# An fp32 decoder layer on eight cores: tensor starts at multiples of 512 bytes, and every sixth feed-forward low part made by GpSimd

## What was changed

The large tensors are allocated behind all the small ones and a padding tensor, so that they begin at multiples of 512 bytes in each partition; no tensor changes its size. In the feed-forward layer the tiles 5, 11, 17, ... 65 of 66 (11 tiles, the last one of the kernel among them) have their low part made by POOL; `split_ready` and the semaphores that count the low parts follow `by_pool`.

```diff
 def by_pool(n):
 
-    return n <= T_V[0] + 1
+    return n <= T_V[0] + 1 or n >= T_FF and (n - T_FF) % 6 == 5
...
-        ident = sb("ident", [P, P])
-        ident_r = sb("ident_r", [P, P], R32)
-        mask_r = sb("mask_r", [P, P], R32)
-        ones = sb("ones", [P, P])
         eps = sb("eps", [P, 1])
         par = sb("par", [P, N_PARAM])
         stat = sb("stat", [P, 3, N_BLOCKS])
         out_stat = sb("out_stat", [P, 3])
         xstat = sb("xstat", [P, 5, XH])
+        c_sig = sb("c_sig", [P, NC_TOK])
+        u_pad = sb("u_pad", [P, 2, NC_TOK])
+        a_c = sb("a_c", [P, NA_TOK])
+        a_pad = sb("a_pad", [P, NA_TOK])
+        nmax = sb("nmax", [P, 2])
+        prob_sum = sb("prob_sum", [P, 2])
+        rsum = sb("rsum", [P, 2])
+        sb("to_512", [P, 88])
+        ident = sb("ident", [P, P])
+        ident_r = sb("ident_r", [P, P], R32)
+        mask_r = sb("mask_r", [P, P], R32)
+        ones = sb("ones", [P, P])
         w_raw = sb("w_raw", [P, RAW, T])
         w_hi = sb("w_hi", [P, SPLIT, T], R32)
         w_lo = sb("w_lo", [P, SPLIT, T], R32)
         o_t = sb("o_t", [P, KD, 2, P], R32)
-        c_sig = sb("c_sig", [P, NC_TOK])
-        u_pad = sb("u_pad", [P, 2, NC_TOK])
         u_acc = sb("u_acc", [P, KD, P])
         u_odd = sb("u_odd", [P, P])
-        a_c = sb("a_c", [P, NA_TOK])
-        a_pad = sb("a_pad", [P, NA_TOK])
...
-        nmax = sb("nmax", [P, 2])
-        prob_sum = sb("prob_sum", [P, 2])
-        rsum = sb("rsum", [P, 2])
```

## The program it belongs to

```python
def hybrid_mixer(h, ...):
    z = jnp.einsum("btd,de->bte", h, w_in)           # q, k, v, convolution and gate inputs
    # short gated convolution, forgetting attention, 31-tap convolution; merged by gates
    return jnp.einsum("btd,de->bte", merged, w_o)

def swiglu_ffn(h, w_gate_up, w_down):
    g, u = jnp.split(jnp.einsum("btd,df->btf", h, w_gate_up), 2, axis=-1)
    return jnp.einsum("btf,fd->btd", jax.nn.silu(g) * u, w_down)

x = x + hybrid_mixer(rms_norm(x, mix_norm[l]), ...)
x = x + memory_cross_attention(rms_norm(x, xattn_norm[l]), mem_n, ...)
x = x + swiglu_ffn(rms_norm(x, ffn_norm[l]), w_gate_up[l], w_down[l])
return rms_norm(x, final_norm)                       # all float32; D_MODEL 1024, D_FF 2816
```

## The kernel as it stood

| | before |
|---|---|
| time, median of 3 runs | 590.58 us (590.57 to 590.95) |
| the profiled execution's own time | 591.03 us |
| its span, slowest core (core 2) | 589.2 us; the cores 587.1 to 589.2 us |
| TensorE (PE) busy | 572.2 us, 97% |
| DVE busy | 469.0 us, 80% |
| ScalarE (ACT) busy | 336.4 us, 57% |
| POOL busy | 36.2 us, 6% |
| mean DMA rate | 206 GB/s |

### Profiler output for the unedited kernel

The page is one execution under the profiler, slowest core; times in us unless marked ns, Lnnn a source line. Parts: engine busy times, 40 slices in busy tenths (PEclk is TensorE's granted clock), DMA queues, the critical chain, the costliest instruction groups (busy, mean ns, idle before and its releaser), DMA issues.

```text
span 589.2 us, 9382 instructions; the slowest of 8 cores (587.1 to 589.2 us)
## 1 busy us (share of the span) xinstructions
PE 572.2 (97%) x3704; PEld 499.9 (85%) x3704; DVE 469.0 (80%) x744; ACT 336.4 (57%) x425; POOL 36.2 (6%) x62
## 2 busy tenths in 40 slices
PE   7799999999999999999999999999899999999995
PEld 5799898998998998989989887888649987888884
DVE  4767788894994993957949987999867779999994
ACT  5758373643433543336335256869556669877774
POOL 2323100010010000100101010000000000000000
PEclk9899999999999999999999999999999999999999
DMA  8903743832821722414525679999999959999940
GB/s 242 331 9 109 225 145 98 247 122 75 252 70 72 228 97 85 166 72 146 179 72 180 181 192 317 341 343 342 335 308 326 334 171 326 334 345 321 335 148 36
DMA packets 34573, 121.64 MB, mean 206 GB/s; under 512 B 4753, under 2 KB 4913, under 8 KB 34514
## 3 DMA queue, kind: packets, MB, share of 16 engines
q1 hardware_dynamic: 32256, 116.93, 60.1%
q0 software_dynamic: 2128, 3.96, 2.5%
q10 hardware_dynamic: 146, 0.16, 0.1%
HBM read 120.36 MB, written 0.66 MB: 205 GB/s over the span
## 4 chain that ended last, share of the span: by engine, by line
PE 87%; DVE 6%; DMA 2%; ACT 2%; issue 2%; SPq 1%; DVEq 0%; ACTq 0%
PE ps L455 27%; PE ps L712 19%; PE ps L422 16%; PE ps L439 7%; PE ps L514 5%; PE ps L436 4%; DVE w_lo L400 3%; DMA xin<-x 2%; PE ps L834 2%; PE ps L815 2%; PE ps L969 2%; ACT w_hi L393 1%; PE ps L731 1%; PE ps L817 1%; PE ps L868 1%
## 5 line engine op out<-in xcount | busy, mean ns | idle before, releaser
L400 DVE TENSOR_TENSOR w_lo<-w_raw,w_hi 128x1024 fp32r<-128x1024 f32 x114 | 137.4, 1232 | 14.7 <-ACT w_hi L393 14.6
L393 ACT ACTIVATE w_hi<-w_raw 128x1024 fp32r<-128x1024 f32 x118 | 120.7, 1050 | 24.2 <-PE ps L439 16.1
L712 PE MATMUL ps<-w_hi,h_b 128*128 128x256 f32 x384 | 69.8, 282 | 0.0
L439 PE MATMUL ps<-h_b,w_hi 128*128 128x260 f32 (+1 forms) x256 | 62.3, 320 | 0.0
L712 PEld LDWEIGHTS ps<-w_hi,h_b 128*128 128x128 f32 x384 | 59.5, 189 | 0.0
L455 PE MATMUL ps<-w_hi,n_t 128*128 128x512 f32 x176 | 57.7, 399 | 0.0
L712 PE MATMUL ps<-w_lo,h_b 128*128 128x256 f32 x192 | 53.9, 281 | 0.0
L712 PE MATMUL ps<-w_hi,h_a 128*128 128x256 f32 x256 | 46.5, 282 | 0.4 <-DVE u_acc L1401 0.4
L524 DVE TENSOR_TENSOR kk<-ps,kk 128x1024 fp32r<-128x1024 f32 x8 | 9.8, 1219 | 46.3 <-ACT kk L521 46.3
L422 PE MATMUL ps<-h_a,w_hi 128*128 128x512 f32 (+1 forms) x144 | 43.6, 388 | 1.3 <-DVE h_a L524 1.3
L436 PE MATMUL ps<-h_b,w_lo 128*128 128x130 f32 (+1 forms) x256 | 43.8, 252 | 0.0
(11 more groups left out here) (251 smaller groups left out, 1278.3 us busy)
## 6 DMA issues: line engine op xcount, KB each, us to landing
w_raw<-wt SPq DMA_DIRECT2D x121, 512.0 KB, 6.3
raw_mid<-wt SPq DMA_DIRECT2D x36, 512.0 KB, 10.6
raw_more<-wt SPq DMA_DIRECT2D x28, 512.0 KB, 11.9
raw_early<-wt SPq DMA_DIRECT2D x13, 512.0 KB, 9.8
xin<-x SPq DMA_DIRECT2D x8, 512.0 KB, 12.5
raw_late<-wt SPq DMA_DIRECT2D x7, 512.0 KB, 9.6
raw_last<-wt SPq DMA_DIRECT2D x6, 512.0 KB, 9.8
row<-rows POOLq DMA_DIRECT2D x3, 512.0 KB, 9.7
```

The costliest lines, as they stand in the source:

```text
L393: act.activation(hi, source, ACT.Copy).then_inc(w_hi_done, 1)
L400: eng.tensor_tensor(lo, source, hi.bitcast(F32), ALU.subtract).then_inc(w_lo_p if by_pool(n) else w_lo_v, 1)
L439: last = pe.matmul(both, w[HI][:, block], moving(kd), start=(kd == 0), stop=(kd == KD - 1))
L712: last = pe.matmul(o, x(kd)[a], both_tiles(n, b, kd), start=(kd == 0 and a == b), stop=(kd == KD - 1 and a == LO))
```

## On the chip

About level: a run takes 0.48% more time than it did.

The changed kernel takes 593.55 us (593.32 to 593.68, 4 runs) against 590.58 us: the ratio is 1.0048, with an interval of 1.0031 to 1.0066. It is slower by about 3 us.

What follows compares the result with a forecast made beforehand. TensorE was taken to bound the feed-forward layer, DVE close behind. 12.7 us added, less 3.7 idle and about 3 beside PSUM reads, left 6; less half of a 5.3 us lead, about 3.5 us: 594.0 us, range 589.8 to 600.0.

Steps and rivals of the forecast that it cites:

- a moved low part costs DVE more than it saves: Feed-forward layer: each tile moved to POOL stops DVE's low parts for 2.37 us where it saved 1.22 us.
- The price of the tiles: Feed-forward layer: the 11 tiles moved to POOL were to make the kernel about 3.5 us slower.
- 12.7 us of work: Feed-forward layer, DVE: 11 moved tiles at 1.15 us each, the time added before anything is subtracted.
- 3.7 us of idle time: Feed-forward layer, DVE: idle 3.7 of 90 us, subtracted from the added time.
- 3 us beside operations that read PSUM: Feed-forward layer: estimated time POOL runs beside DVE operations reading PSUM, about 3 us, subtracted; leaves 6 us.
- half of a lead of 5.3 us: End of the feed-forward layer: DVE's low parts finish 5.3 us ahead of TensorE's need; half absorbs added time.
- the aligned starts count for nothing: Feed-forward layer: no DMA wait in the chain and TensorE without gaps, so the starts were given 0 us.
- a way to the other side: TensorE's products or early loads held back by tensor starts; 1% per product gives 5.7 us, kernel 587 us; faster 0.17.
- The total: Whole kernel: 594.0 us predicted, 589.8 to 600.0 us, with chance 0.70 for slower.

## Review

### Why the total was right, and which steps were not

**The main cause.** The kernel is 3 us slower, 593.55 us against 590.58 us, because each GpSimd low part reads SBUF and holds up DVE, by more than the aligned starts give back to TensorE. With the aligned starts alone the kernel took 586.95 us against 590.88 us; with the GpSimd tiles alone it took 594.76 us. So the tiles, put on top of the aligned starts, take back the 3.9 us and 3.0 more. With GpSimd as long at work on the same 11 tiles, but filling them with zeros and reading nothing, it took 587.86 us, and none of DVE's low parts was held up. The feed-forward layer (from its entry to the first addition of its product to the result, mean of the cores) took 94.1 us before, 97.8 us with the whole change, and 91.9 us with the fills.

**That a moved low part costs DVE more than it saves: right.** The prediction read from two places at the start of the kernel before that DVE's operations with two SBUF inputs stand while GpSimd works, and took 2.37 us of hold-up for each saved 1.22 us. In the layer of the changed kernel eleven rows of DVE's low parts, one for each moved tile, are together 21.4 us longer than undisturbed ones (each row counted at 1.22 us and 1.14 us for each further low part in it), so 1.95 us for each tile. Each hold-up is the whole of what is left of GpSimd's operation: in one place it ran from 533.09 to 536.08 us, and DVE's low part, recorded for 3.43 us, ended at 537.16. The Trainium skill says this in SBUF — State Buffer, section "Who interferes with whom": DVE with two SBUF inputs contends with a GpSimd instruction that reads SBUF, and not with one that only writes it. The traces agree in both halves: low parts of 3.43 us beside the subtraction, of at most 1.23 us beside the fills with zeros.

**The price of the tiles: the mechanism right, the size near for the old starts.** The sum was 12.7 us of work, less 3.7 us of idle time and 3 us beside operations that read PSUM, and less half of a lead of 5.3 us that DVE was said to have at the end: 3.5 us. Alone the tiles cost 3.9 us (594.76 less 590.88); by the mean of the cores the layer grew by 2.8 us (96.9 less 94.1).

Two terms of that sum do not stand on rows. The 3 us were an estimate without a row under it. Measured, the eleven hold-ups came to 21.4 us where 11 of 2.37 us are 26.1, so 4.7 us less and not 3. And the lead was read from one tensor's low parts, of which the last began at 574.5 us. The last low part of all, of another tensor, came later in the kernel before:

```profile
576.51 1.22 DVE L400 TENSOR_TENSOR w_lo<-raw_late,w_hi 128x1024 fp32r<-128x1024 f32 x1
```

It ends at 577.7 us, so the lead was 3.3 us (582.4 less 577.7 less 1.4) and not 5.3. (Behind the one that ends at 575.7 us, two tiles of 1.4 us follow, which would leave 3.9.) With 3.3 us the sum would have been about 4.5 us. That only half of the lead counts was a guess, and no run tests it.

With the aligned starts the tiles cost 6.9 us (2.97 and 3.93 us, each against the kernel before of its own runs), and in the layer 5.9 us (97.8 less 91.9). Two things in the traces make the difference. TensorE's faster products would have cut the layer from 94.1 to 91.9 us, and a layer that DVE limits has no use for that: from 526 to 581 us the chain of the changed kernel runs through DVE, where that of the tiles alone has two stretches of 16.79 us that TensorE limits. And the last GpSimd operation fell between DVE's last two low parts (4.55 us in place of 2.34), on every core, where in the old layout it fell beside the gating and held up nothing. The layer takes 97.8 us, against 96.9 us with the tiles alone; that the last tile makes these 0.9 us fits the rows, but no run moved this tile alone.

**That the aligned starts count for nothing: wrong, and this is the step that failed.** It was argued from the absence of waits: no DMA in the layer's chain, and TensorE at clock 1.00 without gaps. But a chain of products without gaps says nothing of how long a product should take. With both operands' tensors at the same place within 512 bytes a product of 512 columns takes 0.227 us in place of 0.233. With the aligned starts alone the kernel is 3.9 us faster for it, after what its products of 256 columns lose (96 of them take 11.51 us in place of 11.36). The prediction did name this as a way to the other side, with TensorE's 0.233 us held back by the starts, but kept it out of the sum. It also took the GpSimd tiles as absorbed there, and they were not. Its 587 us for that case does not follow from its own saving of 5.7 us, which gives 584.9; that the kernel with the aligned starts alone measured 586.95 us is a coincidence.

**The total.** The forecast of 594.0 us lies near the 593.55 us by luck, because two misses cancel: 3.9 us of gain that were not counted, and 3.4 us by which the tiles cost more than the 3.5 us of the sum.

### What to carry to other kernels

Before work is moved from DVE to GpSimd, ask what both read. Where both have their inputs in SBUF, as here, a GpSimd operation of 2.35 us held DVE up for 1.95 us on average and freed it of 1.22, and on a DVE that is near its limit that is a loss at once. When a change has two independent halves, run each alone: here a gain of 3.9 us was hidden by a cost of 6.9. And a TensorE without gaps can still be made faster: compare the time of the same product between groups of one profile, and look at where the tensors of the faster group begin.

### What the runs showed of the hardware that was not expected

In these runs the length of a float32r product goes with how the starts of its stationary and its moving tensor stand to each other. Of the products with `w_lo` moving 512 columns over `n_t`:

| weights begin, past a multiple of 512 bytes | `n_t` begins | mean of one | time of the kernel | against the kernel before of the same runs |
|---|---|---|---|---|
| 128 | 160 | 395 ns | 590.58 us | |
| 0 | 160 | 394 ns | 594.42 us | +3.2 us |
| 128 | 0 | 394 ns | 590.85 us | -0.3 us |
| 0 | 0 | 390 ns | 586.95 us | -3.9 us |
| 160 | 160 | 390 ns | 586.94 us, one run | -4.3 us |

The mean is the recorded length of one product, and the products overlap: in the chain 72 of them take 16.79 us at 395 ns and 16.36 us at 390, 0.233 and 0.227 us for one, which is 2.6%. Within 512 bytes `n_t` began 0, 32, 160 and 384 bytes behind the weights. As 384 is three times 128 and did not do, agreement within 128 bytes is not enough; whether agreement within 256 bytes would do, and what in the chip is the reason, stays open.

Products of 256 columns with the weights stationary go another way: 96 of them take 11.36 us in the kernel before and 11.51 us with the aligned starts, 1.3% more, in these runs wherever the weights did not begin 128 bytes past a multiple of 512 (11.51 to 11.52 us at 0 and at 160, 11.36 to 11.40 us at 128). Why was not tried. It is one part of the 3.2 us that the kernel lost with the weights alone moved, of which 2.9 us lie ahead of the feed-forward layer; how the rest divides was not followed.
